# A two-layer encoder step: the RWKV-7 state scan woven over three chunks with half-height operands, and the channel mixer run in two halves with split weights

## The chip, the core and the metric

The program runs on one core of a Trainium2 chip, as one launch. The metric is the device time of an execution in microseconds (us). The kernel before was timed three times: 4548.41 us in the median, 4545.41 to 4553.81 us in all.

A core has five engines with a queue each. TensorE (PE) multiplies matrices into eight PSUM banks, and its weight loads are shown as PEld. VectorE (DVE) and ScalarE (ACT) read PSUM and SBUF. GpSimd (POOL) and SyncE (SP) mainly start transfers here. Order between engines is kept by semaphores that the kernel sets and waits for by hand.

## The reference

Two layers are applied to 1024 prompt tokens and to 64 sample tokens. Layer 0 mixes by a gated convolution and forgetting attention, layer 1 by RWKV-7. After each stands the same channel mixer. What the change touches is the mixer and the state scan, which stand in the reference as follows.

```python
def swiglu(x, w_gate, w_up, w_down):                 # 1024 -> 2816 -> 1024
    return (jax.nn.silu(x @ w_gate) * (x @ w_up)) @ w_down

    def step(S, inp):                                # RWKV-7, 16 heads, state 64 x 64 per head
        r_t, w_t, k_t, v_t, kk_t, b_t = inp
        sa = jnp.einsum('bhvk,bhk->bhv', S, -kk_t)
        S = S * w_t[:, :, None, :] + sa[..., None] * b_t[:, :, None, :] + v_t[..., None] * k_t[:, :, None, :]
        return S, jnp.einsum('bhvk,bhk->bhv', S, r_t)
...
    S_fin, o = lax.scan(step, wkv_prev.astype(f32), xs)
```

All of it is float32.

## The kernel before

**Layout.** Activations lie feature-major: a tile of 128 features by 1092 tokens (1024 prompt, 64 sample, 4 of padding), eight tiles for the 1024 features. A dense product is made in units of one output tile. A unit goes over the tiles of the contraction, and for each over three pieces of 364 tokens, into one of two sets of three PSUM banks.

**Two kinds of unit.** `unit` (L356, matmul at L369) multiplies float32 by float32. `split_unit` (L377, matmul at L390) has each operand as a rounded upper part and a rest, both in the type float32r, and adds three products (upper times upper, upper times rest, rest times upper). DVE makes the upper part of a weight chunk and its rest in `split_chunk` (L1264 and L1265). The profile shows a float32 matmul as two MATMUL records, a float32r matmul as one.

**The channel mixer.** For each of the 22 hidden tiles there is a gate unit and an up unit, all as `split_unit`. ACT takes the gate through silu (L1006), and DVE multiplies with up (L1459) into `B`. Then the down product has eight `unit`s over 22 tiles of `B` in float32. ACT copies each out (L983) and squares it, DVE sums the squares (L1239), and the next norm starts with `sums` (L403). Weights come through four slots `W` that SP fills.

**The scan.** The 1024 steps are made in 16 chunks of 64 tokens and a 17th chunk for the sample group, with the 16 heads as eight pairs. A pair has its two heads on the partition halves 0 to 63 and 64 to 127; the pairs are two groups g of four. Of each chunk PE makes, in this order of dependence: Gram products (`gram`, L683); turned keys and values (`token_major`, L697); the turned strict part (`turn_n`, L714); a triangular inverse M in five levels, each of a turned M (L741), Y (L747) and Z (L767); from the old state the right side P1 (`state_and_values`, L723 and L725); the solution U = M P1 (L783); outputs from U and the old state (L790 and L792); and the new state (L797). `chunk` (L729) does a chunk's inverse and products one after the other, and puts the next chunk's Gram products and turns between its levels. Two buffers `u` alternate, and a loop body holds two chunks, eight times. Before the loop and before the sample chunk, `full_clock` (L705) runs matmuls whose results nobody reads.

**Zero blocks.** The state `ST` and the matrix `Ms` of a pair are kept as 128 by 128 with two diagonal 64 by 64 blocks and zeros beside them, and the turned values in `ZA` twice, so that L725 and L792 contract over all 128 partitions and add the zeros in. The turn of M at L741 is one 128 by 128 transpose for a pair. The products at L747, L767 and L783 are 64 by 64 for each head, on the partition half of the head. In the rows of the profile, `128*64` is the weight tile: contracted partitions by output partitions.

**Order.** PE runs its queue in the order of the code. DVE and ACT evict in orders written to match (`chunk` at L1623 and L1159). GpSimd loads a chunk (L1879), doubles two of its parts (L1882, L1883) and tells PE by `z_dup`. `lend_h` (L1786) stores the residual stream, which the mixer's inputs overwrite, and brings it back during the down product.

Of the kernel before, what the change touches and what calls it, by code (L numbers as in the profile page):

```python
# [21 lines left out]
F32R = mybir.dt.float32r  # L22
# [6 lines left out]
P = 128  # L29
D = 1024  # L30
KT = D // P
# [26 lines left out]
SLOT = HALF * P  # L58

MIXER = 4 * (NF // 2) + 2 * KT + 2 * KT  # L60
# [66 lines left out]
def build_trunk(nc, I, O, stop=99):  # L127
    ctx = ExitStack()
    with ctx:
# [11 lines left out]
        with ExitStack() as rounded:  # L141
            Hr, Ar, Br, Wr, TMr = (rounded.enter_context(nc.sbuf_tensor(n, shape, F32R)) for n, shape in (
                ("H_r", [P, KT, T]), ("A_r", [P, KT, T]), ("B_r", [P, NF, T]), ("W_r", [P, SLOTS, SLOT]),
                ("TM_r", [P, 4, T])))
# [3 lines left out]
        W = sb("W", [P, SLOTS, SLOT])  # L148
        TM = sb("TM", [P, 4, T])
        cst = sb("cst", [P, NCST])  # L150
# [24 lines left out]
                 "mixer": (TMr[:, 2, 0:KT * P], TMr[:, 3, 0:KT * P])}  # L175
# [7 lines left out]
        def enter(t, stage):  # L183
# [29 lines left out]
        Z = [[Bf[:, 4608 * u + 1536 * j:4608 * u + 1536 * j + 1536].rearrange("p (a n) -> p a n", a=NPAIR)  # L213
              for j in range(3)] for u in range(2)]
        BK, UV, BKUV, Gs, Ms, AB = [], [], [], [], [], []
        o_ = 9 * T
        for _ in range(2):
            BK.append(Bf[:, o_:o_ + NPAIR * P].rearrange("p (a n) -> p a n", a=NPAIR))
            UV.append(Bf[:, o_ + NPAIR * P:o_ + 2 * NPAIR * P].rearrange("p (a n) -> p a n", a=NPAIR))
            BKUV.append(Bf[:, o_:o_ + 2 * NPAIR * P].rearrange("p (j a n) -> p a j n", j=2, a=NPAIR))  # L220
            o_ += 2 * NPAIR * P
            for part, w_ in ((Gs, 2 * P), (AB, C), (Ms, P)):
                part.append(Bf[:, o_:o_ + NPAIR * w_].rearrange("p (a n) -> p a n", a=NPAIR))
                o_ += NPAIR * w_
        P1 = Bf[:, o_:o_ + NPAIR * C].rearrange("p (a n) -> p a n", a=NPAIR)
        assert o_ + NPAIR * C <= NF * T
        ST = Tf[:, 0:NPAIR * P].rearrange("p (a n) -> p a n", a=NPAIR)
        MT, Y = (Tf[:, NPAIR * (P + C * j):NPAIR * (P + C * j + C)].rearrange("p (a n) -> p a n", a=NPAIR)
                 for j in range(2))

# [18 lines left out]
        def pset(s):  # L249
# [8 lines left out]
        d_h = scratch("d_h", [P, KT, T])  # L258
        d_bk = scratch("d_bk", [NPAIR, P, (NCHUNK + 1) * P])
# [12 lines left out]
                 "z_done", "c_done", "c_ready", "c_u", "c_st", "c_in", "chunk_done", "st_ready", "state_in", "state_out", "pa_done", "pb_done",  # L272
                 "o_all", "l_in", "l_out", "dve_p", "act_p", "pool_p", "gn_ready"]
# [10 lines left out]
        def _(sp):  # L284
# [28 lines left out]
            def channel_mixer(l):  # L313
                with t.loop(NF // 2, chunk=4) as i:
                    for j in range(4):
                        chunk(I["wgu"][l, bass.ds(i * 4 + j, 1)].rearrange("a p n -> (a p) n"), KT * P)
                with t.loop(KT // 2, chunk=4) as i:
                    for j in range(4):
                        chunk(I["wdown"][l, bass.ds(i * 4 + j, 1)].rearrange("a p n -> (a p) n"), SLOT)

# [28 lines left out]
        def _(pe):  # L349
# [27 lines left out]
            def split_unit(xh, xl, cols=P, arriving=False):  # L377

                s, mm, rd = t.unit()
                pe.wait_ge(S[f"read{s}"], t.val(f"read{s}", -1))  # L380
                slot, _ = t.chunk()
                t.up("w_used")
                pe.wait_ge(S["wl_ready"], t.up("wl_ready"))
                wh, wl = wh_of(t), Wr[:, slot, 0:KT * P]
                for j in range(KT):
                    if arriving:
                        pe.wait_ge(S["xl_ready"], t.up("xl_ready"))
                    for n, (w, x) in enumerate(((wh, xh), (wh, xl), (wl, xh))):
                        for c in range(NCH):
                            ins = nc.tensor.matmul(ps[0:cols, NCH * s + c, 0:CH], w[:, j * cols:(j + 1) * cols],  # L390
                                                   x[j][:, c * CH:(c + 1) * CH],
                                                   start=(j == 0 and n == 0), stop=(j == KT - 1 and n == 2))
                            if j == 0 and n == 0 and c == 0:
                                first_use(ins)
                ins.then_inc(S["mm_done"], 1)
# [196 lines left out]
            def channel_mixer():  # L592
# [6 lines left out]
                split_units(2 * NF, xh, xl)  # L599

                pe.wait_ge(S["read0"], t.val("read0"))
                pe.wait_ge(S["read1"], t.val("read1"))
# [72 lines left out]
            def heads(g):  # L675

                return ((4 * g + a, a, h, slice(C * h, C * h + C)) for a in range(4) for h in range(2))
# [1370 lines left out]
```

## Time and profile before

| What | us |
|---|---|
| median of three runs | 4548.41 |
| the profiled execution, its device time | 4553.29 |
| its span on the core | 4551.7 |
| PE busy | 4088.5 (90%) |
| DVE busy | 1366.7 (30%) |
| ACT busy | 923.0 (20%) |
| POOL busy | 196.6 (4%) |

Busy time is the time in which an engine had at least one instruction under way; overlapping instructions count once. The mean duration of a matmul is longer than its share of the time, since matmuls overlap: what one costs in a full queue is the stretch divided by the count. PEclk is the granted clock of TensorE, 1.00 for 2.4 GHz and 0.50 for 1.2 GHz. In a row of a timeline, what stands in brackets is the idle time ahead of it and who ended it.

### The profile page before, as it was taken

The page shows a single profiled execution, that of the slowest core. Times are in us where ns is not written, and L with a number is a line of the kernel's source. Part 1 is how long each engine was busy: PE and PEld are TensorE (multiplying, and loading weights), DVE is VectorE, ACT ScalarE, POOL GpSimd, SP SyncE. Part 2 cuts the span into 40 slices and gives each one's busy share as a digit, 9 for nine tenths or more (in the row PEclk, how much of TensorE's full clock was granted, in tenths as well). Part 3 has the DMA queues.
Part 4 walks back from the last instruction along what each step waited for, and adds up shares of the span by engine and source line. Part 5 has one row for each costly group of instructions (what it writes and reads, how often), then busy time and mean ns, then how long its engine had stood idle before and what let it go on. Part 6 is the DMA issues. An engine that isn't in the chain of part 4 may idle for free.

```text
span 4551.7 us, 62685 instructions
## 1 busy us (share of the span) xinstructions
PE 4088.5 (90%) x26796; PEld 3293.8 (72%) x26796; DVE 1366.7 (30%) x2012; ACT 923.0 (20%) x1386; POOL 196.6 (4%) x329
## 2 busy tenths in 40 slices
PE   7997997889999999887998868888878999999988
PEld 5995665779999766673565547777657999976657
DVE  2133221252222000422103645656565221200042
ACT  2002222220000000214312423334333000000020
POOL 0001000000000000000000211111110000000000
PEclk9995555899999999896998989999988999999999
DMA  2110002211111210002223621111131111121001
GB/s 103 62 42 25 19 18 66 91 68 44 44 44 44 84 34 23 33 30 80 106 76 132 265 94 46 37 37 37 31 138 67 42 46 41 46 82 38 25 32 64
DMA packets 66483, 277.53 MB, mean 61 GB/s; under 512 B 8496, under 2 KB 10816, under 8 KB 62064
## 3 DMA queue, kind: packets, MB, share of 16 engines
q0 software_dynamic: 32576, 151.93, 9.5%
q1 hardware_dynamic: 33728, 122.86, 8.0%
q8 instruction: 155, 2.54, 0.2%
q14 instruction: 24, 0.20, 0.0%
HBM read 207.08 MB, written 67.68 MB: 60 GB/s over the span
## 4 chain that ended last, share of the span: by engine, by line
PE 83%; DVE 9%; issue 3%; ACT 2%; DMA 1%; POOL 0%; SPq 0%; DVEq 0%; ACTq 0%; POOLq 0%
PE ps L390 36%; PE ps L369 24%; PE ps L488 3%; PE ps L511 2%; DVE A L1229 2%; PE ps L747 2%; PE ps L741 2%; PE ps L767 1%; DVE B L1229 1%; DVE B L1636 1%; PE ps L647 1%; PE ps L498 1%; PE ps L403 1%; PE ps L461 1%; DVE A_r L1280 1%
## 5 line engine op out<-in xcount | busy, mean ns | idle before, releaser
L369 PE MATMUL ps<-B,W 128*128 128x364 f32 (+1 forms) x3600 | 1115.2, 472 | 28.4 <-DVE B L1229 24.9
L369 PEld LDWEIGHTS ps<-B,W 128*128 128x128 f32 (+1 forms) x3600 | 683.1, 190 | 455.3 <-issue 31.7
L390 PE MATMUL ps<-A_r,TM_r 128*128 128x364 f32 x2736 | 605.5, 330 | 0.0
L390 PE MATMUL ps<-H_r,W_r 128*128 128x364 f32 (+1 forms) x2616 | 576.7, 329 | 0.0
L390 PE MATMUL ps<-H_r,TM_r 128*128 128x364 f32 x2352 | 521.0, 330 | 18.1 <-DVE A_r L1280 18.1
L390 PEld LDWEIGHTS ps<-A_r,TM_r 128*128 128x128 f32 x2736 | 476.4, 189 | 0.0
L390 PEld LDWEIGHTS ps<-H_r,W_r 128*128 128x128 f32 (+1 forms) x2616 | 453.9, 187 | 1.9
L390 PEld LDWEIGHTS ps<-H_r,TM_r 128*128 128x128 f32 x2352 | 408.3, 188 | 22.5 <-issue 14.5
L1239 DVE TENSOR_TENSOR TM<-TM 128x1092 f32<-128x1092 f32 x28 | 36.3, 1296 | 676.6 <-ACT TM L846 676.6
L1264 DVE CAST TM_r<-W 128x1024 fp32r<-128x1024 f32 x114 | 78.4, 688 | 408.2 <-PE ps L390 388.4
L1459 DVE TENSOR_TENSOR B<-ps,TM 128x1092 f32 (+1 forms) x44 | 57.0, 1296 | 468.9 <-PE ps L390 468.9
L983 ACT ACTIVATE A<-ps 128x1092 f32<-128x1092 f32 x32 | 34.6, 1081 | 791.7 <-PE ps L369 639.6
L1636 DVE COPY_PREDICATED B<-lvl,ps 64x256 f32<-64x256 uint8 x340 | 150.5, 443 | 87.5 <-PE ps L767 82.5
L390 PE MATMUL ps<-B_r,W_r 128*128 128x364 f32 x768 | 171.6, 332 | 0.0
L1143 ACT ACTIVATE TM<-ps 64x256 f32<-64x256 f32 x340 | 128.3, 377 | 199.5 <-PE ps L741 197.5
L741 PE MATMUL ps<-cst,B 128*128 128x128 f32 x680 | 116.8, 297 | 53.2 <-issue 41.1
L390 PE MATMUL ps<-B_r 128*128 128x364 f32 x768 | 151.8, 334 | 13.0 <-DVE B_r L1291 13.0
L421 PE MATMUL ps<-TM,cst 128*128 128x364 f32 x288 | 106.8, 528 | 55.6 <-ACT TM L846 55.6
L1006 ACT ACTIVATE TM<-ps 128x1092 f32<-128x1092 f32 x44 | 47.7, 1084 | 475.1 <-PE ps L390 474.9
L390 PEld LDWEIGHTS ps<-B_r 128*128 128x128 f32 x768 | 133.5, 192 | 14.2 <-issue 14.2
L1265 DVE TENSOR_TENSOR W_r<-W,TM_r 128x1024 fp32r<-128x1024 f32 x114 | 139.7, 1226 | 3.9
L390 PEld LDWEIGHTS ps<-B_r,W_r 128*128 128x128 f32 x768 | 135.7, 191 | 0.0
(274 smaller groups left out, 4463.5 us busy)
## 6 DMA issues: line engine op xcount, KB each, us to landing
W<-in_wgu SPq DMA_DIRECT2D x88, 512.0 KB, 3.2
W<-in_wdown SPq DMA_DIRECT2D x32, 704.0 KB, 4.1
W<-in_wrkv SPq DMA_DIRECT2D x24, 512.0 KB, 3.3
d_h<-H POOLq DMA_DIRECT2D x16, 546.0 KB, 3.0
H<-d_h POOLq DMA_DIRECT2D x2, 4368.0 KB, 14.9
d_bk<-A POOLq DMA_DIRECT2D x8, 1088.0 KB, 4.4
d_ar<-A POOLq DMA_DIRECT2D x8, 1088.0 KB, 7.8
B<-d_bk POOLq DMA_DIRECT2D x17, 512.0 KB, 5.3
```

The lines of the kernel that those rows point to most:

```text
L369: ins = nc.tensor.matmul(ps[0:cols, NCH * s + c, 0:CH], W[0:rows, slot, j * cols:(j + 1) * cols], xs[n][0:rows, c * CH:(c + 1) * CH], star ...
L390: ins = nc.tensor.matmul(ps[0:cols, NCH * s + c, 0:CH], w[:, j * cols:(j + 1) * cols], x[j][:, c * CH:(c + 1) * CH], start=(j == 0 and n = ...
L421: ins = nc.tensor.matmul(ps[:, NCH * s + c, 0:CH], k("ones"), TM[:, j % 2, c * CH:(c + 1) * CH], start=(j == 0), stop=(j == KT - 1))
L488: nc.tensor.matmul(st[:, n0 // 512, 0:n1 - n0], Qs[r, P0 + P * qb:P0 + P * qb + P], Ks[r, P0 + n0:P0 + n1], start=True, stop=True)
L511: ins = nc.tensor.matmul(ps[:, 6 + h, 0:C], PT[u % 2][:, P * blk:P * blk + P], VP[b][:, blk, C * h:C * h + C], start=(blk == 0), stop=(blk ...
L741: ins = nc.tensor.transpose(ps[:, 2 * g + 1, P * a:P * a + P], M[:, p, :], k("ident"))
L747: ins = nc.tensor.matmul(ps[r, 2 * g, C * a:C * a + C], AB[u][r, p, :], M[r, p, r], start=True, stop=True)
L1143: ins = nc.scalar.activation(dst[r, 4 * g:4 * g + 4, :], ps[r, bank, :].rearrange("p (a n) -> p a n", a=4)[:, :, r], ACT.Copy)
L1229: return nc.vector.scalar_tensor_tensor(out=out, in0=in0, scalar=scalar, in1=in1, op0=op0, op1=op1)
L1264: step(nc.vector.tensor_copy(wh, w))
L1265: nc.vector.tensor_tensor(Wr[:, slot, 0:n], w, wh, ALU.subtract).then_inc(S["wl_ready"], 1)
L1636: ins = nc.vector.copy_predicated(M[r, 4 * g:4 * g + 4, r], four(lvl[r, l, :]), four_of(2 * g, 1)[r])
```

## The change

**The mixer** goes twice over half of the hidden tiles (11 of 22): gate and up for these, then their part of the down product. A hidden tile is split into an upper part (ACT copy) and a rest (DVE subtraction), and the down weights are split by DVE as the others are, in chunks of six and five tiles. The down product is thus made by `split_unit`. The first half's result goes through `TM` to HBM (`d_y`); GpSimd brings it back into `A`, and DVE adds the second half's to it.

**The scan** keeps `ST`, `Ms` and their partners as 64 columns for each pair, without zeros; the second product of the old state contracts over 64 partitions. One pass of the new `chunk(c)` makes the inverse of chunk c+1, the products of chunk c, and the Gram products and turns of chunk c+2, in one woven order. M and the strict part are turned by 64 by 64 matmuls with the identity. Setting M to the identity moves from DVE to GpSimd. The loop body holds four chunks, three times; chunks 12 to 15 are written out behind it.

```diff
-            def split_unit(xh, xl, cols=P, arriving=False):
+            def split_unit(xh, xl, cols=P, arriving=False, chunks=(KT,), mids=False):
...
+                        if mids:
+                            pe.wait_ge(S["mid_split"], t.up("mid_split"))
...
-                mid = [B[:, j, :] for j in range(NF)]
-                with t.loop(KT // 2, chunk=4, w_used=4, mm_done=2, read0=1, read1=1, w0=16, w1=16, w2=16, w3=16):
+                for half in range(2):
...
+                    mh, ml = ([Br[:, HALF * o + j, :] for j in range(HALF)] for o in range(2))
                     for j in range(2):
-                        unit([HALF, HALF], mid)
+                        split_unit(mh, ml, chunks=DOWN, mids=(j == 0))
...
+                    nc.vector.tensor_tensor(c3(TM[:, j, :]), pset(s), c3(TM[:, j, :]), ALU.mult).then_inc(S[f"read{s}"], 1)
...
+                    dve.wait_ge(S["mid_hi"], t.up("mid_hi"))
...
+                    nc.vector.tensor_tensor(lo, TM[:, j, :], hi, ALU.subtract).then_inc(S["mid_split"], 1)
...
+                            nc.vector.tensor_tensor(c3(A[:, m, :]), pset(s), c3(A[:, m, :]), ALU.add).then_inc(S[f"read{s}"], 1)
...
-                            if h:
-                                ins = nc.tensor.transpose(ps[:, 2 * g + 1, P * a:P * a + P], M[:, p, :], k("ident"))
+                    ins = nc.tensor.matmul(ps[r, MT_BANK, 256 * g + C * a:256 * g + C * a + C], Ms[c % 2][r, p, :],
+                                           k("ident")[r, r], start=True, stop=True)
...
-                    nc.tensor.matmul(ps[r, 2 * g + 1, o:o + C], G[:, p, P * h + C - C * h:P * h + P - C * h],
-                                     uv[:, p, r], start=True, stop=False, skip_group_check=True)
-                    ins = nc.tensor.matmul(ps[r, 2 * g + 1, o:o + C], ZA[:, p, C:2 * C],
-                                           ST[:, p, r], start=False, stop=True, skip_group_check=True)
+                    nc.tensor.matmul(pu(g, a, r), Gs[c % 2][:, p, o:o + C], UV[c % 2][:, p, r],
+                                     start=True, stop=False, skip_group_check=True)
+                    ins = nc.tensor.matmul(pu(g, a, r), ZA[c % 4][r, p, C:2 * C], ST[r, p, :],
+                                           start=False, stop=True, skip_group_check=True)
...
+            def chunk(c, prepare=True):
+
+                n = c + 1
+                m_and_y(n, 0, 0)
+                turn_n(n, 1)
+                from_state(c, 0)
+                m_and_y(n, 0, 1)
+                z(0, 0)
+                from_state(c, 1)
+                z(0, 1)
+                m_and_y(n, 1, 0)
+                solve(c, 0)
+                m_and_y(n, 1, 1)
+                z(1, 0)
+                solve(c, 1)
+                token_major(n, 0)
+                z(1, 1)
+                m_and_y(n, 2, 0)
+                outputs(c, 0)
+                m_and_y(n, 2, 1)
+                z(2, 0)
+                to_state(c, 0)
+                token_major(n, 1)
...
-            with t.loop(NCHUNK // 2, **per):
-                chunk(0)
-                chunk(1)
-            full_clock(11)
-            pe.wait_ge(S["state_in"], 32)
-            chunk(0, more=False)
+                for c in range(4):
+                    chunk(c)
+            for c in range(12, NCHUNK):
+                chunk(c, prepare=c + 2 <= NCHUNK)
```

On PE, the down product of the mixer was one run of float32 matmuls, 66 for each output tile. In the kernel before it reads:

```order
L369 MATMUL ps<-B,W 128x364 x66
L359 REGISTER_ALU
L369 MATMUL ps<-B,W 128x364 x33
L366 REGISTER_ALU
L369 MATMUL ps<-B,W 128x364 x33
```

The 66 are 22 hidden tiles by three pieces of tokens, in one unit. In the changed kernel PE comes from the last up unit of a half (`H_r`, `W_r`) to the down product; `DW_r` holds the upper part of the down weights, `B_r` both parts of the hidden tiles:

```order
L408 MATMUL ps<-A_r,TM_r 128x364 x3
L408 MATMUL ps<-H_r,W_r 128x364 x3
L101 REGISTER_ALU
L101 COMPARE_AND_BRANCH
L408 MATMUL ps<-B_r,DW_r 128x364 x6
L408 MATMUL ps<-B_r,W_r 128x364 x3
```

Each hidden tile and output tile had three matmuls of float32 and has nine of float32r; nothing of another kind stands between.

The second place is PE in the scan, where the right side P1 is made from the old state. In the kernel before, group 0 of a chunk begins, after Y of the inverse's first level (L747), with pairs of L723 and L725, both of which contract 128 partitions:

```order
L741 MATMUL ps<-cst,B 128x128 x4
L747 MATMUL ps<-B 64x64 x8
L735 REGISTER_ALU
L741 MATMUL ps<-cst,B 128x128 x4
L747 MATMUL ps<-B 64x64 x8
L760 ISA
L723 MATMUL ps<-B 64x64
L725 MATMUL ps<-TM,B 64x64
```

L723 gives the part of the chunk's values, L725 that of the old state. In the changed kernel L765 turns M, L773 makes Y and L742 turns the strict part. L797 contracts 128 partitions and L799 contracts 64:

```order
L773 MATMUL ps<-B 64x64 x8
L709 REGISTER_ALU
L737 REGISTER_ALU
L742 MATMUL ps<-cst,B 64x64 x8
L793 ISA
L797 MATMUL ps<-B 64x64
L799 MATMUL ps<-TM,B 64x64
```

The pairs stand as before, eight for a group, but the two matmuls of a pair now have weight tiles of different height. The outputs (L820 and L822 for L790 and L792) change in the same way.

The third place is DVE around the fourth level of a chunk's inverse. In the kernel before it takes Z of that level (L1636), then group 0 of the next chunk's Gram products (L1615, L1619), then Y and Z of the last level:

```order
L1636 COPY_PREDICATED B<-lvl,ps 64x4x64 x4
L1641 ISA
L1610 ISA
L1615 COPY_PREDICATED B<-lvl,ps 64x4x64 x2
L1619 TENSOR_TENSOR B<-ps,cst 128x4x128 x2
L1629 REGISTER_ALU
L1630 COPY TM<-ps 128x256
L1629 REGISTER_ALU
L1630 COPY TM<-ps 128x256
L1636 COPY_PREDICATED B<-lvl,ps 64x4x64 x4
```

The last level's Z (the last row) follows both copies of Y at once. In the changed kernel L1775 copies Y, L1780 takes Z into M, L1801 takes the Gram products of chunk c+2, and L1810 and L1812 make the new state of chunk c:

```order
L1780 COPY_PREDICATED B<-lvl,ps 128x256
L1774 REGISTER_ALU
L1775 COPY TM<-ps 128x256
L1801 TENSOR_TENSOR B<-ps,cst 128x4x128
L1809 REGISTER_ALU
L1810 TENSOR_TENSOR TM<-ps,TM 128x256
L1812 ISA
L1812 TENSOR_TENSOR TM<-TM,eLC 128x256
L1774 REGISTER_ALU
L1775 COPY TM<-ps 128x256
L1801 TENSOR_TENSOR B<-ps,cst 128x4x128
L1780 COPY_PREDICATED B<-lvl,ps 128x256
```

The state's two instructions, which stood behind all levels, now stand between the two copies of Y, as the Gram products do, and Z is taken by one instruction for a group in place of two.

## Rows read from the trace of the kernel before

**Rows 1.** The chain that ended last, by engine: shares of the span.
```profile
PE 83%; DVE 9%; issue 3%; ACT 2%; DMA 1%; POOL 0%; SPq 0%; DVEq 0%; ACTq 0%; POOLq 0%
```

**Rows 2.** Stretches: busy us (count) of PE, PEld, DVE, ACT, POOL; PEclk, DMA, GB/s.
```profile
1100.00:1500.00 400.00, 400.00 (x2408) 400.00 (x2408) 85.55 (x85) 29.89 (x26) 0.00 (x0) 1.00 0.14 46
1600.00:1800.00 200.00, 200.00 (x656) 124.25 (x655) 6.48 (x5) 10.96 (x10) 0.00 (x0) 1.00 0.10 32
2762.29:3189.96 427.67, 366.76 (x7488) 312.71 (x7489) 255.54 (x576) 169.96 (x432) 45.43 (x61) 0.95 0.15 39
```

**Rows 3.** Timeline, PE at both ends of layer 0's down product: start, us, what.
```profile
1520.43 39.88 PE L369 MATMUL ps<-B,W 128*128 128x364 f32 x124 [1.76 <-DVE B L1459]
...
1848.99 1.58 PE L403 MATMUL ps<-TM,cst 128*128 128x364 f32 x2 [3.65 <-DVE TM L1239]
```

**Rows 4.** Groups by line, 1100 to 1500, DVE and ACT: count, busy, mean, idle.
```profile
L1265 DVE TENSOR_TENSOR W_r<-W,TM_r 128x1024 fp32r<-128x1024 f32 x34 | 41.7, 1226 | 1.2
L1264 DVE CAST TM_r<-W 128x1024 fp32r<-128x1024 f32 x34 | 23.4, 688 | 147.1 <-PE ps L390 147.1
L1459 DVE TENSOR_TENSOR B<-ps,TM 128x1092 f32 x16 | 20.7, 1296 | 162.7 <-PE ps L390 162.7
L1006 ACT ACTIVATE TM<-ps 128x1092 f32<-128x1092 f32 x17 | 18.4, 1084 | 172.7 <-PE ps L390 172.6
```

**Rows 5.** The page's DMA issues: the residual stream brought back.
```profile
H<-d_h POOLq DMA_DIRECT2D x2, 4368.0 KB, 14.9
```

**Rows 6.** Timeline, PE in one chunk around Z of the first level.
```profile
2942.24 0.34 PE L723 MATMUL ps<-B 128*64 128x64 f32 x4
...
2942.47 0.34 PE L723 MATMUL ps<-B 128*64 128x64 f32 x4
...
2942.70 0.22 PE L725 MATMUL ps<-TM,B 128*64 128x64 f32 x1
2942.85 1.15 PE L767 MATMUL ps<-TM 64*64 64x64 f32 x32
2943.78 0.22 PE L767 MATMUL ps<-TM 64*64 64x64 f32 x2
2943.93 0.34 PE L723 MATMUL ps<-B 128*64 128x64 f32 x4
```

**Rows 7.** The chain in order of time, two pieces: start, us, what.
```profile
2880.44 1.09 PE ps L683 x16
...
2891.87 0.72 PE ps L697 x16
```

**Rows 8.** Timeline, PE where three chunks begin; first and third follow a branch.
```profile
2762.29 1.09 PE L741 MATMUL ps<-cst,B 128*128 128x128 f32 x4 [4.87 <-issue]
2797.30 0.63 PE L741 MATMUL ps<-cst,B 128*128 128x128 f32 x4 [0.88 <-issue]
2834.03 1.09 PE L741 MATMUL ps<-cst,B 128*128 128x128 f32 x4 [5.15 <-issue]
```

**Rows 9.** Groups by line in 2720 to 3180, DVE evictions of the scan.
```profile
L1636 DVE COPY_PREDICATED B<-lvl,ps 64x256 f32<-64x256 uint8 x261 | 115.5, 443 | 68.1 <-PE ps L767 64.3
L1630 DVE COPY TM<-ps 128x256 f32<-128x256 f32 x130 | 52.6, 421 | 75.8 <-PE ps L747 75.6
L1619 DVE TENSOR_TENSOR B<-ps,cst 128x512 f32<-128x512 f32 x52 | 33.5, 686 | 0.8
```

**Rows 10.** Timeline, PE: start of the scan, before the sample chunk, behind the scan.
```profile
2677.96 6.10 PE L705 MATMUL ps<-cst 128*128 128x512 f32 x10 [31.60 <-POOL B L1883]
...
3258.46 9.70 PE L705 MATMUL ps<-cst 128*128 128x512 f32 x22 [1.17 <-DVE TM L1648]
...
3296.95 3.91 PE L403 MATMUL ps<-A,cst 128*128 128x364 f32 x12 [1.00 <-issue]
```

**Rows 11.** Stretches as in Rows 2: behind a branch, and one thinly used.
```profile
2904.40:2909.90 5.50, 5.38 (x57) 4.32 (x57) 0.85 (x2) 1.51 (x4) 0.37 (x1) 0.51 0.77 229
...
1892.00:1902.00 10.00, 7.18 (x39) 5.97 (x38) 10.00 (x9) 4.46 (x4) 0.00 (x0) 1.00 0.00 0
```

More of the change, by code:

```diff
@@ L823, in mean @@
+            for g in range(2):
+                await_("c_in")
+            pe.wait_ge(S["oo_read"], t.val("oo_read", 1))
             def mean(i):
@@ new lines, in channel_mixer @@
+                for half in range(2):
+                    if half:
+                        for j in range(2):
+                            act.wait_ge(S[f"y_out{j}"], t.val(f"y_out{j}"))
+                    mid_tiles(None, 0, 0, first=True)
+                    with t.loop(HALF // 2, mm_done=4, read0=2, read1=2, mid_ready=2, mid_hi=2) as i:
+                        for j in range(2):
+                            mid_tiles(i, 1 - j, 1 + j)
+                    if half == 0:
+                        for j in range(KT):
+                            s, mm, rd = t.unit()
+                            act.wait_ge(S["mm_done"], mm)
+                            if j < 2:
+                                act.wait_ge(S["mid_split"], t.val("mid_ready"))
+                            else:
+                                act.wait_ge(S[f"y_out{j % 2}"], t.val(f"y_out{j % 2}"))
+                            nc.scalar.activation(c3(TM[:, j % 2, :]), pset(s), ACT.Copy).then_inc(S[f"read{s}"], 1)
+                            t.up(f"y_out{j % 2}", 16)
@@ L1009, in channel_mixer @@
+                act.wait_ge(S["mid_split"], t.val("mid_ready"))
+                log_and_exp()
+                for j in range(KT):
+                    s, mm, rd = t.unit()
+                    act.wait_ge(S[f"read{s}"], rd)
+                    square(A[:, j, :])
                 post_and_pre()
@@ L1183, in _ @@
             act.wait_ge(S["st_ready"], 1)
+            act.sem_inc(S["oo_read"], 1)
+            for g in range(2):
+                turned_n(0, g)
             for g in range(2):
                 token_major(0, g)
[L1186 to L1190 removed]
+            for l in range(NL):
+                for g in range(2):
+                    turned_m(g)
@@ new lines, in _ @@
+            turned_n(1, 0)
+            with t.loop(3, t_done=8 * NL, n_done=8, tok_done=8, a_done=8, u_done=8, oo_done=8) as i:
+                for c in range(4):
+                    chunk(c, i * (4 * C) + (P0 + C * c))
+            for c in range(12, NCHUNK):
+                chunk(c, P0 + C * c, prepare=c + 2 <= NCHUNK)
+            for g in range(2):
+                from_state(g)
+            for g in range(2):
+                solved(NCHUNK, g)
+            for g in range(2):
+                outputs(g, S0)
@@ L1583, in _ @@
             for u in range(2):
[L1584 removed]
+                nc.vector.memset(ZV[u], 0.0)
             for c in (0, S0 - PAD):
@@ L1667, in mean @@
+            with t.loop(3, g_done=8, m_init=4, y_done=8 * NL, z_done=8 * NL, st_done=8, st_read=8) as i:
+                for c in range(4):
+                    chunk(c, bass.ds(i * 4 + c, 1))
+            for c in range(12, NCHUNK):
+                chunk(c, slice(c, c + 1), prepare=c + 2 <= NCHUNK)
+            for g in range(2):
+                new_state(slice(NCHUNK, NCHUNK + 1), g)
             def mean(i):
@@ new lines, in _ @@
+            init_m(0)
+            init_m(1)
+            double_chunk(0)
+            double_chunk(1)
+            pool.wait_ge(S["tok_done"], t.up("tok_done", 2))
+            load_chunk(2, 2)
+            double_chunk(2)
+            with t.loop(3, u_done=8, tok_done=8, zi0=96, zi1=96) as i:
+                for c in range(4):
+                    chunk(c, i * 4 + c)
+            for c in range(12, NCHUNK):
+                chunk(c, c, prepare=c + 2 <= NCHUNK, load=c + 3 <= NCHUNK)
+            pool.wait_ge(S["c_in"], 2 + 2 * NCHUNK)
```

772 lines of the change are left out of this document (444 added, 328 removed).

## The prediction

> **What bounds the kernel now.** I read the chain that ended last first: 83% of the span lies on PE, 9% on DVE [rows 1]. So a stage's time is PE's queue, except where PE waits, and I took stage by stage the price of a matmul from the stretches. In gate and up PE is busy all the time at full clock: 2408 records in 400 us are 166.1 ns for a float32r matmul of 364 columns. In the down product it is as full: 656 records in 200 us, 304.9 ns, and a float32 matmul is two records [rows 2]. In the scan PE is busy 366.8 of 427.7 us, at a mean clock of 0.95 [rows 2]: there the sum needs both the prices and the waits. That stretch is 12 chunks, so 35.64 us each. The scan as a whole runs from 2677.96 to 3296.95, 619 us [rows 10].
>
> **The mixer.** In a layer the down product takes from 1520.43 to 3.65 us ahead of 1848.99, 324.9 us [rows 3]. It becomes 8 output tiles x 22 hidden tiles x 9 matmuls = 1584, at 166.1 ns 263.1 us. I take the price from gate and up, as form, columns and engine are those. Saved: 61.8 us; with the steady 304.9 ns for its 1056 records it would be 58.9. I take 59.5, for two layers 119.
>
> What the edit adds lies on DVE, ACT and the queues. Splitting a down chunk costs DVE 6/8 or 5/8 of 688 + 1226 ns [rows 4], 2.6 us for the two chunks of an output tile, which occupies PE for 99 x 0.166 = 16.4 us: hidden six times over. A hidden tile adds an ACT copy (about 1.08 us, as the silu) and a DVE subtraction (about 1.30) behind the multiplication [rows 4]; behind these stand the next weight splits (1.9 us each) of a gate unit and an up unit of 72 x 0.166 = 12.0 us. That is 1.3 + 1.1 + 1.3 + 1.9 = 5.6 us from the end of one up unit, before the weights of the next up unit, which are due after 12: hidden. At the turn to the down product PE now waits for hidden tiles one by one, and the last comes eleventh, 3.7 us after the up unit and 15 us before its turn. So the wait of 1.76 us there goes too, 3.5 us in two layers [rows 3]. The first half's result goes out during its eight tiles and comes back during the second half's (132 us); the residual stream, as large, takes 14.9 us [rows 5]. Behind the last tile DVE's addition replaces an ACT copy: 0.2 us more, twice. Mixer in all: -122 us. If a cover fails, it fails as a wait of some 4 us at one of six turns (into a down product four times, between the halves twice): at most 24 us.
>
> **The scan: prices.** On one side of a change of weight tile, PE runs like this: 4 + 4 records of 128 by 64 from 2942.24 to 2942.47, so 8 in 0.235 us, or 59 ns from start to start in each of two output halves that run side by side. The 32 records of 64 by 64 from 2942.85 to 2943.93 are 30 ns each, beside the change [rows 6]. At the change itself the last start is at 2942.70 and the next at 2942.85, and again 2943.78 and 2943.93: 0.15 us each time [rows 6]. The second stands in the code without any wait. So a change of the tile's height costs 0.12 us over the 0.03, and it also ends the running side by side of the halves.
>
> The Trainium skill, "TensorEngine Tiling (Array Packing)", Tiling Modes, says that a change of the tiling mode, other than a change of the tile, lets the engine drain. The 0.15 us agree with it. By this rule the new pairs would drain twice each, and the sum is the forecast below; by its opposite the sum is that of the first rival.
>
> **The scan: a chunk.** The new order changes the tile's height inside every pair for P1 and for the outputs. I count 8 pairs x 2 groups x 2 products = 32 pairs, each two runs of two records, so 64 runs; a run costs 59 ns to its second record and 150 ns to the next run: 0.208 x 64 = 13.3 us. Run side by side without changes the same 128 records would cost 128 x 0.0294 = 3.8 us. No row of this trace shows an alternation that short. The bounds are 3.8 us (no drain) and 13.3; I take 13.3, since the nearest rows are two changes without a wait and both show 0.15.
>
> The rest of a chunk on PE: 272 matmuls of 64 by 64 (five levels of 16 for the turned M, 16 for Y and 16 for Z, 16 to solve, 16 to turn the strict part), 544 records x 30 ns = 16.3 us. New state: 32 x 29 ns = 0.9. Gram: two of 1.09, turned keys and values two of 0.72 [rows 7], with their changes in: 3.6. Some 12 other changes: 1.4. Sum 35.5 us, 26.0 without the drain.
>
> Waits: nearly every eviction (0.42 to 0.69 us [rows 9]) now lies beside the other chunk's products. One remains. In the fourth level DVE does Gram products and the new state between the two copies of Y; I add up in its new order: Z taken, Y 0.42, mask 0.69, state 0.42 + 0.1 + 0.42, Y 0.42, mask 0.69 [rows 9], and PE's second Gram product, which needs that bank, stands about 1.2 us. The first products of the next chunk stand 0.3 us for the last mask. So 1.5 us, and a chunk takes 37.1 us.
>
> Before, a chunk without a branch of the loop took 2834.03 - 5.15 + 0.88 - 2797.30 = 32.5 us [rows 8]. The two chunks of an iteration took 71.7, so a branch costs 6.5 us: some 4 us of standing, then half clock, 0.51 in the stretch behind it [rows 11]. There were seven branches back, now two.
>
> **The scan: its sum.** Start: the dummy matmuls 6.1 [rows 10], Gram products and turns of chunk 0 one after the other some 10, its inverse without cover some 23.5 (five levels of 3.2, two Gram products, DVE between them): 40. Then 16 x 37.1 = 594, two branches 13. End: dummy matmuls 9.7 [rows 10], and for the sample chunk the products alone: 13.3 + 1.9 for solving and state + 3 of waits: 28. In all 675, 56 more than 619. GpSimd starts about 2 us earlier, as two DVE settings of M ahead of it are gone.
>
> **The sum.** -122 + 56 - 2 = -68 us. The profiled execution took 4553.3, which gives 4485; it lay 4.9 over the median, a tenth of a percent, which I leave in the range.
>
> **The rivals.** (1) No drain, or a part: short runs on different heights pass each other, as the output halves do. A chunk then takes 26.0 us and more waits, as less covers them: 29. The scan is 40 + 464 + 13 + 21 = 538, 81 less than before; the total 4553 - 122 - 81 - 2 = 4348. With half the price of a change, 4417. For it: two records of different halves start together in the dense rows; against it: both changes in [rows 6] stop both halves. (2) The clock falls, and the kernel is slower than before. If the runs that stop and start leave PE at half clock, the work there takes about 1.7 times as long (L741 1.09 against 0.63 [rows 8]). It needs 68 us to eat the gain: 68/0.7 = 97 us of scan work at half clock, 2.6 chunks' worth of 16. With half the work of the scan at half clock: 300 x 0.7 = 210 us, 4695. For it: behind the branches the clock stood at 0.51. Against it: there PE had stood idle before, and with PE busy 7.2 of 10 us the clock held at 1.00 [rows 11]; the dense levels between lie above that. (3) The mixer's gain doesn't come, since DVE, with splits, products and sums, holds PE up: by the sums above DVE has 2.6 us of work in 16.4 and about 6.5 in 24. At a wait of 4 us for each of 32 output tiles of both layers it would be 4485 + 128 = 4613; nothing in the rows points there.
>
> **How the numbers follow.** The forecast has 0.60, with 4450 to 4525 of its own (a chunk 1.5 us less or 2 us more). Rival 1 has 0.25, most of it between 4340 and 4420. Rival 2 has 0.08, and rival 3 with others that take the gain 0.07. The range of 4345 to 4530 holds the forecast and most of rival 1, and leaves both slower cases out. No change is within 0.2%, 9 us, about what this kernel's runs can tell. Faster: 0.59 + 0.25 + 0.04 = 0.88; same 0.02; slower 0.10.
>
> **What would show it.** In the profile after: the down product's groups at about 166 ns a record and 263 us for both halves of a layer, with no wait at the turn; if it shows waits for DVE, the mixer's step is wrong. In the scan: chunks 37 us apart; L797 with L799 and L820 with L822 about 3.3 us for a group of eight pairs, starts 0.15 us apart at each change. If a group takes about 1 us, the drain is the wrong step and the time is near 4350. PEclk near 1.00 in the scan but behind two branches; 0.5 elsewhere would be rival 2. The wait of PE's second Gram product (L727) for DVE is about 1.2 us. The prediction is wrong if the scan is shorter than before.

## The result: slower by about one percent

The changed kernel takes 4593.88 us in the median of three runs (4591.48 to 4606.13). Against the kernel before this is a ratio of 1.0105, with a 95% interval of 1.0074 to 1.0137. The forecast was 4485 us, with a range of 4345 to 4530: the time lies above the range, and the sign is the other one.

The two profiled executions have spans of 4551.7 and 4592.3 us, 40.6 apart. By stages:

| Stage | before | after | difference | forecast |
|---|---|---|---|---|
| layer 0's mixer, from the sums of the norm before it to the end of its down product | 949.7 to 1845.3 | 946.5 to 1779.0 | -63.2 | -61 |
| scan, first dummy matmul to the sums behind it | 2677.96 to 3296.95 | 2610.61 to 3398.63 | +169.0 | +56 |
| all behind the scan, with layer 1's mixer | 1254.8 | 1193.7 | -61.1 | -61 |
| the rest | | | -4.2 | -2 |

The mixer gave what was forecast. The scan lost three times as much as forecast.

### The profile page after: what moved, and what is told of

It reads as the page before. It is cut to its first block, busy times and chain, and to the rows that moved or that the text cites. A ratio compares the mean times of both kernels' runs of the same rounds, so it can differ in the third digit from the quotient of the medians.

```text
span 4592.3 us, 70027 instructions
## 1 busy us (share of the span) xinstructions
PE 4188.7 (91%) x30300; PEld 3611.7 (79%) x30300; DVE 1410.0 (31%) x1926; ACT 870.7 (19%) x1206; POOL 221.5 (5%) x375
## 3 DMA queue, kind: packets, MB, share of 16 engines
q0 software_dynamic: 37136, 169.82, 10.4%
## 4 chain that ended last, share of the span: by engine, by line
PE 86%; DVE 8%; ACT 2%; issue 2%; DMA 1%; POOL 0%; SPq 0%; DVEq 0%; ACTq 0%; POOLq 0%
PE ps L408 48%; PE ps L382 10%; PE ps L507 3%; PE ps L530 2%; DVE A L1370 2%; PE ps L783 2%; PE ps L773 2%; PE ps L765 2%; PE ps L797 2%; PE ps L799 2%; PE ps L820 2%; PE ps L822 2%; PE ps L422 1%; DVE B L1370 1%; PE ps L675 1%
## 5 line engine op out<-in xcount | busy, mean ns | idle before, releaser
L382 PE MATMUL ps<-B,W 128*128 128x364 f32 (+1 forms) x1488 | 467.9, 475 | 24.9 <-DVE B L1370 24.9
L382 PEld LDWEIGHTS ps<-B,W 128*128 128x128 f32 (+1 forms) x1488 | 281.4, 190 | 206.9 <-issue 27.1
L408 PE MATMUL ps<-B_r,DW_r 128*128 128x364 f32 x2112 | 408.9, 329 | 0.0
L408 PE MATMUL ps<-B_r,W_r 128*128 128x364 f32 x1824 | 405.0, 330 | 0.0
L408 PEld LDWEIGHTS ps<-B_r,DW_r 128*128 128x128 f32 x2112 | 358.8, 188 | 0.0
L408 PEld LDWEIGHTS ps<-B_r,W_r 128*128 128x128 f32 x1824 | 319.6, 190 | 0.0
L1775 DVE COPY TM<-ps 128x256 f32<-128x256 f32 x170 | 72.0, 423 | 326.2 <-PE ps L773 325.4
L765 PE MATMUL ps<-cst,B 64*64 64x64 f32 x2720 | 140.1, 241 | 10.5 <-issue 6.7
L773 PE MATMUL ps<-B 64*64 64x64 f32 x2720 | 138.3, 241 | 4.0 <-ACT B L1261 4.0
L440 PEld LDWEIGHTS ps<-TM,cst 128*128 128x128 f32 x288 | 59.9, 215 | 104.1 <-issue 65.1
```

The lines of the kernel that those rows point to most:

```text
L382: ins = nc.tensor.matmul(ps[0:cols, NCH * s + c, 0:CH], W[0:rows, slot, j * cols:(j + 1) * cols], xs[n][0:rows, c * CH:(c + 1) * CH], star ...
L440: ins = nc.tensor.matmul(ps[:, NCH * s + c, 0:CH], k("ones"), TM[:, j % 2, c * CH:(c + 1) * CH], start=(j == 0), stop=(j == KT - 1))
L765: ins = nc.tensor.matmul(ps[r, MT_BANK, 256 * g + C * a:256 * g + C * a + C], Ms[c % 2][r, p, :], k("ident")[r, r], start=True, stop=True)
L773: ins = nc.tensor.matmul(ps[r, g, C * a:C * a + C], AB[c % 2][r, p, :], Ms[c % 2][r, p, :], start=True, stop=True)
```

## The profile after

The chain of the changed kernel, by engine. Beside [rows 1], PE has a larger share and the standing called issue a smaller one.

```profile
PE 86%; DVE 8%; ACT 2%; issue 2%; DMA 1%; POOL 0%; SPq 0%; DVEq 0%; ACTq 0%; POOLq 0%
```

Stretches of the changed kernel, with the columns of [rows 2]: a piece of the down product, the whole scan, five chunks without a branch, and two pieces of three microseconds in one chunk.

```profile
1252.00:1382.00 130.00, 130.00 (x783) 130.00 (x782) 25.61 (x34) 8.71 (x8) 3.73 (x7) 1.00 0.24 78
...
2610.61:3398.63 788.02, 749.80 (x13089) 638.03 (x13089) 241.89 (x544) 164.81 (x408) 68.51 (x95) 0.87 0.11 28
...
3055.05:3276.91 221.86, 215.45 (x3840) 185.62 (x3841) 70.81 (x161) 48.46 (x121) 22.06 (x30) 0.87 0.12 32
...
2876.00:2879.00 3.00, 3.00 (x25) 2.19 (x24) 0.00 (x0) 0.10 (x1) 0.00 (x0) 1.00 0.02 5
2879.50:2882.50 3.00, 3.00 (x52) 2.88 (x52) 0.42 (x1) 0.77 (x2) 0.00 (x0) 0.50 0.00 0
```

The first row is the mixer's price: 783 records in 130 us are 166.0 ns. The third gives the chunk: 221.86 / 5 = 44.4 us, at a mean clock of 0.87. The last two are what the forecast lacked. In the stretch of alternating products PE counts as busy all the time, with 25 records in 3 us; right behind it the granted clock is 0.50, and the dense products that stand there pay for it. Over the whole scan the mean is 0.87, so some 205 of its 788 us ran at half clock; a piece of the old scan had a mean of 0.95 [rows 2].

PE at both ends of the first half's down product, and at the end of the second half's, from the timeline:

```profile
1251.44 0.66 PE L408 MATMUL ps<-H_r,W_r 128*128 128x364 f32 x3
1251.94 1.14 PE L408 MATMUL ps<-B_r,DW_r 128*128 128x364 f32 x6
...
1383.26 0.66 PE L408 MATMUL ps<-B_r,W_r 128*128 128x364 f32 x3
1383.76 0.66 PE L408 MATMUL ps<-H_r,TM_r 128*128 128x364 f32 x3
...
1782.99 3.29 PE L422 MATMUL ps<-TM,cst 128*128 128x364 f32 x6 [3.99 <-DVE TM L1379]
```

PE goes into the down product and out of it without a pause: 131.8 us for the first half, 132.0 for the second, which starts at 1647.02. The 1.76 us of [rows 3] are gone, and the wait behind the last tile is 3.99 us instead of 3.65.

PE in one chunk of the scan, from the timeline: P1 of group 0, the dense products behind it, P1 of group 1, and the dense products behind the outputs of group 0.

```profile
2875.61 0.33 PE L797 MATMUL ps<-B 128*64 128x64 f32 x2
2875.87 0.32 PE L799 MATMUL ps<-TM,B 64*64 64x64 f32 x2
2876.13 0.33 PE L797 MATMUL ps<-B 128*64 128x64 f32 x2
...
2879.63 1.05 PE L765 MATMUL ps<-cst,B 64*64 64x64 f32 x14
...
2880.49 1.05 PE L773 MATMUL ps<-B 64*64 64x64 f32 x14
...
2882.43 0.47 PE L797 MATMUL ps<-B 128*64 128x64 f32 x2
2882.83 0.33 PE L799 MATMUL ps<-TM,B 64*64 64x64 f32 x2
2883.09 0.33 PE L797 MATMUL ps<-B 128*64 128x64 f32 x2
...
2898.08 0.62 PE L765 MATMUL ps<-cst,B 64*64 64x64 f32 x14
```

Two single records, from a narrower stretch: the second one of the first run, and the first one of the next.

```profile
2875.72 0.22 PE L797 MATMUL ps<-B 128*64 128x64 f32 x1
2875.87 0.27 PE L799 MATMUL ps<-TM,B 64*64 64x64 f32 x1
```

A run of two records takes 0.257 us to the next run (2875.61 to 2876.13 is two): 0.11 to its second record and 0.15 from there to the next run. At half clock it takes 0.40 us (2882.43 to 2882.83). The 64 by 64 products at L765 and L773 need 53 ns each at half clock, where [rows 6] have 30. The clock doesn't fall behind every group. Over the five chunks the dense products stand at half clock behind all ten groups of P1, but behind only two of the ten groups of outputs; behind the others, as in the row at 2898.08, they need 29 ns.

The waits of PE in the scan, from the view of waits: line, who was waited for, us in total, times, longest.

```profile
PE ps L727 <- DVE B L1801: 15.4, 16, 2.5
...
PE ps L765 <- issue: 6.7, 2, 3.5
```

The wait at L727 is the one that was forecast, 0.9 us per chunk instead of 1.2. Two branches are left, at 3.5 and 3.3 us.

## The experiments

Two theories were set against each other. The height theory: the scan loses by the changes of the weight tile's height inside each pair, with what they do to the clock. The order theory: the three-deep order itself, its waits and its 48 more matmuls per chunk are dear. All times are medians against the kernel before on the same chip.

### The change cut in two

**The mixer alone, on the old scan.** 

> The kernel before with the change's mixer alone; the scan is the old one. Height theory (the loss lies in the scan, in the changes of the weight tile's height): between the two profiles the scan starts 67 us earlier and the part behind it is 61 us shorter, so about 4548 - 126 = 4422 us, with the scan at its 619 us. Rival (the mixer's buffers, queues or DVE work also slow other stages): the stages outside the two mixers are longer than before, and the time is above 4450.

Measured 4467.64 us, ratio 0.9818 (0.9798 to 0.9838): 45 us less gain than expected, and above the 4450 that the rival had named. The part behind the scan is 1193.3 us long and the scan starts at 2616.8, so both mixers gave their 61 us. The missing time is in the scan, 656.5 us instead of 619.0, though its code is the same. What it hangs on is followed up below.

**The alternation alone, on the old order.**

```diff
-                    ins = nc.tensor.matmul(..., ZA[:, p, C:2 * C], ST[:, p, r], start=False, ...)
+                    ins = nc.tensor.matmul(..., ZA[r, p, C:2 * C], ST[r, p, r], start=False, ...)
...
-                        ins = nc.tensor.matmul(..., ST[:, p, r], ZA[:, p, 0:C], start=False, ...)
+                        ins = nc.tensor.matmul(..., ST[r, p, r], ZA[r, p, 0:C], start=False, ...)
```

> The kernel before, in which only the second products of the old state (L725 and L792) contract over the 64 partitions of their own head instead of over 128 with zeros; the results are the same numbers. Height theory: 64 runs per chunk at 0.257 us instead of 128 records at 0.03 are 12.6 us more, and the granted clock falls in and behind them as in the changed kernel, some 4 us more: 16 to 17 chunks make 4548 + 210 (clock unaffected) to 4548 + 280 (clock too), 4760 to 4830. Rival, order theory (the loss is the price of the three-deep order, its waits and its 48 more matmuls per chunk): 4548, within 10.

Measured 4851.91 us, ratio 1.0663 (1.0641 to 1.0684): 300 us more, 22 beyond the upper figure. Two edited operands, with the same count and order of matmuls, cost the old kernel more than the whole scan change costs. The order theory had said 4548. What the 22 us beyond the height theory are isn't worked out. The timeline of this kernel's PE, in P1 of group 1:

```profile
2861.77 0.33 PE L725 MATMUL ps<-TM,B 64*64 64x64 f32 x2
2862.03 0.33 PE L723 MATMUL ps<-B 128*64 128x64 f32 x2
...
2862.87 0.47 PE L725 MATMUL ps<-TM,B 64*64 64x64 f32 x2
2863.28 0.47 PE L723 MATMUL ps<-B 128*64 128x64 f32 x2
...
2864.08 1.11 PE L741 MATMUL ps<-cst,B 128*128 128x128 f32 x4
```

The same steps of 0.26 us stand here, then of 0.40, and behind them L741 lasts 1.11 us as it did behind a branch [rows 8]. Its whole scan, as a stretch with the columns of [rows 2]:

```profile
2674.80:3598.40 923.60, 854.31 (x10640) 669.89 (x10640) 359.94 (x812) 240.79 (x612) 63.41 (x84) 0.80 0.09 25
```

It takes 923.60 us instead of 619.0, at a mean clock of 0.80, lower than the 0.87 of the changed kernel.

### The alternation taken out of the changed kernel

**At constant height.** L799 and L822 take all 128 partitions.

```diff
-        ... ZA[c % 4][r, p, C:2 * C], ST[r, p, :], start=False, ...
+        ... ZA[c % 4][:, p, C:2 * C], ST[:, p, :], start=False, ...
```

> The changed kernel, in which L799 and L822 contract over all 128 partitions, so that each output also contains the state of the pair's other head, which isn't the reference's result; order, count of matmuls and waits are unchanged, and no pair changes the height. Height theory: the pairs take 3.8 us per chunk instead of 16.4 and the clock stays up: 44.4 - 12.6 - 4 = 28 us per chunk or a little more where DVE or ACT become the bound, 4594 - 16 x 16 = about 4335, between 4320 and 4380. Order theory: within 20 of 4594.

Measured 4359.84 us, ratio 0.958 (0.9562 to 0.9598), with the scan at 549 us. The order theory is out: order, count and waits are those of the changed kernel.

**Eight and eight.** The same edit is made for P1, shown here, and for the outputs.

```diff
-                for p, a, h, r in heads(g):
...
-                    nc.tensor.matmul(pu(g, a, r), ..., start=True, ...)
-                    ins = nc.tensor.matmul(pu(g, a, r), ..., start=False, ...)
+                for b in range(0, 8, 8):
+                    for p, a, h, r in heads(g)[b:b + 8]:
...
+                        nc.tensor.matmul(pu(g, a, r), ..., start=True, ...)
+                    for p, a, h, r in heads(g)[b:b + 8]:
+                        ins = nc.tensor.matmul(pu(g, a, r), ..., start=False, ...)
```

> The changed kernel, in which the eight first products of a group are issued one after the other and then its eight second products, so the height changes once per group instead of at every matmul. Height theory: 28.5 to 30 us per chunk, 4594 - 15 x 16 = about 4350, between 4320 and 4390, and the granted clock near 1.00 in the scan. Order theory: within 20 of 4594. If it is not the height but the sharing of one accumulator by neighbours that costs, this one falls and the one at constant height doesn't.

Measured 4363.99 us, ratio 0.9585 (0.956 to 0.9609). Height decides, not which products share an accumulator. In this run each start in a bank made the pairs ahead of it lose their first products, so these are missing from its sums. The next version differs only in that flag, and keeps them.

**Eight and eight, one start per bank and half.**

```diff
-                                         start=True, stop=False, skip_group_check=True)
+                                         start=(a == 0), stop=False, skip_group_check=True)
```

> The changed kernel with a group's eight first products ahead of its eight second products, as in the run before, but only the first matmul into a bank for each head half begins an accumulation (start), since a later start in the same bank drops what stood there. Height theory: the same time as that run, 4355 to 4370, and it beats both kernels. Order theory: 4594.

Measured 4359.14 us, ratio 0.9573 (0.9557 to 0.9589). It beats both kernels. PE in one of its chunks, and two stretches of the scan of this kernel:

```profile
2969.76 0.69 PE L798 MATMUL ps<-B 128*64 128x64 f32 x16
2970.37 0.68 PE L801 MATMUL ps<-TM,B 64*64 64x64 f32 x16
2970.89 0.63 PE L765 MATMUL ps<-cst,B 64*64 64x64 f32 x16
```

```profile
2613.03:3162.90 549.87, 492.01 (x13088) 450.06 (x13089) 243.47 (x544) 164.91 (x408) 69.64 (x94) 0.97 0.15 41
...
2940.24:3093.94 153.70, 138.35 (x3894) 128.58 (x3891) 71.60 (x160) 49.33 (x122) 22.73 (x30) 1.00 0.17 46
```

P1 of a group takes 1.13 us (2969.76 to 2970.89) where 16 runs at 0.257 took 4.1, five chunks take 153.70 us, 30.7 each, and the clock stays at 1.00 there.

**Pairs of heads: half as many changes.** Blocks of two heads, 32 runs of four records per chunk.

> The changed kernel, in which the first products of a pair's two heads are issued together and then the second products of both: 32 runs of four records per chunk instead of 64 runs of two. If only the count of changes decides, half of the way from 4594 to 4360 is left: about 4477. Height theory with the clock as a separate price: a run of four records lasts about 0.25 us (two halves side by side, 0.1 for the records and 0.15 for the change), 8 us per chunk instead of 16.6; if the granted clock stays at 1.00 the further 4 us per chunk go too and the time is about 4594 - 16 x 12.5 = 4395; if the clock falls as before, about 4594 - 16 x 8.5 = 4458.

Measured 4394.94 us, ratio 0.9649 (0.9632 to 0.9665): the case in which the clock stays up. Its timeline, a stretch of its scan and the whole of it:

```profile
2900.20 0.34 PE L822 MATMUL ps<-B 128*64 128x64 f32 x4
2900.47 0.33 PE L825 MATMUL ps<-B,TM 64*64 64x64 f32 x4
2900.73 0.34 PE L822 MATMUL ps<-B 128*64 128x64 f32 x4
```

```profile
2700.00:3000.00 300.00, 279.66 (x6968) 249.25 (x6966) 129.89 (x290) 88.22 (x219) 40.79 (x54) 0.98 0.16 43
...
2613.53:3204.71 591.18, 547.39 (x13088) 479.54 (x13089) 244.33 (x544) 164.80 (x408) 70.15 (x95) 0.97 0.14 38
```

A run of four records of both halves takes 0.263 us, no more than a run of two records of one half. With half of the changes, 85% of what lies between 4594 and 4359 is won. So the loss is not one price per change: the clock is a second one, and it is not paid here. Its mean over the scan is 0.97, as in the grouped version.

### What is left in the scan

**Two changes fewer per group.** The outputs take the old state's part first, and the new state follows at once. 

> As the grouped version, and the outputs take the old state's part first, so that their 128-high part stands next to the new state's products, which follow at once: two changes of height fewer per group. Height theory: 4 changes per chunk of 0.12 us, 0.5 us per chunk, 8 us in all: about 4352. Rival (PE at 29.5 us per chunk is bound by waits, for DVE's masks and those the trace calls issue, which take the gain up): no difference from the grouped version, within 5.

Measured 4360.56 us, ratio 0.958 (0.9564 to 0.9596), beside the grouped version's 0.9573: no difference. In the view of waits, from 2650 to 3150, PE waits longer for DVE; the grouped version stands first, this one second:

```profile
PE ps L727 <- DVE B L1804: 12.0, 15, 1.1
PE ps L765 <- DVE B L1783: 1.5, 1, 1.5
...
PE ps L727 <- DVE B L1804: 14.6, 15, 1.7
PE ps L765 <- DVE B L1783: 5.5, 12, 1.5
```

These two waits grew by 6.6 us, most of the 8 that were expected as gain.

**No loop.** All 16 chunks written out. 

> The grouped version, with all 16 chunks of the scan written out and no loop. The two branches cost PE 3.2 and 3.1 us of standing and some 2 us of half clock each: if code that runs straight on arrives in time, about 4359 - 10 = 4349. Rival (the short waits that the trace calls issue, inside runs of matmuls at 29.5 us per chunk, show that the code's arrival is at its limit): no gain, 4359 or above.

Measured 4346.05 us, ratio 0.9544 (0.9522 to 0.9565), 13 us less than the grouped version, as forecast for code that arrives in time. The short waits called issue stay, and what they come from isn't shown.

**DVE's order at the fourth level.**

```diff
                     masked(m, 0, 0)
-                new_state(at, 1)
+                    masked(m, 0, 1)
                 take_y(1)
-                if prepare:
-                    masked(m, 0, 1)
+                new_state(at, 1)
```

> The written-out grouped version, in which DVE takes both masks of group 0's Gram products before it copies the second Y, and makes the new state behind that copy. PE's second Gram product stands 0.8 us for these masks in every chunk. Wait theory: that goes, 16 x 0.8 = 12 us, about 4346 - 12 = 4334. Rival (the next wait, for the second Y or for Z, takes its place, or the code's arrival sets the pace): 4346, within 5.

Measured 4334.34 us, ratio 0.9518 (0.9502 to 0.9533), as expected. The intervals of the two ratios overlap; the scan of the profiled execution is 527.7 us instead of 540.7. PE's second Gram product no longer waits for DVE's masks. In the views of waits, the first row is of the written-out version without this edit, the others of this one, where what is left is small and mostly called issue:

```profile
PE ps L727 <- DVE B L1797: 9.6, 13, 0.8
...
PE ps L765 <- issue: 7.3, 12, 1.3
PE ps L773 <- issue: 6.2, 7, 1.8
PE ps L783 <- issue: 4.6, 7, 1.1
PE ps L773 <- ACT B L1260: 4.2, 16, 0.3
```

This is the best version found: 4.8% under the kernel before.

### Why the same scan was longer behind the new mixer

In the run with the mixer alone, PE stands 9.0 to 10.4 us at each of the seven branches, where it stood 4.7 to 5.2 before [rows 8]. One branch of that kernel, from its timeline, and the stretch of that standing:

```profile
2859.76 1.08 PE L767 MATMUL ps<-cst,B 128*128 128x128 f32 x4 [8.95 <-issue]
```

```profile
2852.00:2859.00 7.00, 0.00 (x0) 0.00 (x0) 1.16 (x3) 0.00 (x0) 2.63 (x3) 0.76 0.62 170
```

PE and ACT do nothing, and GpSimd's load of the next chunk keeps the DMA engines busy (0.62). In the kernel before, the same load comes mostly behind the standing (0.77 in [rows 11]); in the standing itself the DMA engines are busy 0.15:

```profile
2829.00:2834.00 5.00, 0.00 (x0) 0.00 (x0) 2.34 (x6) 0.68 (x2) 2.02 (x3) 0.73 0.15 13
```

Two causes were tried: the load (delayed by a wait for PE's first turned M), and the place of the loop in PE's code (moved by increments of an unused semaphore ahead of the scan).

```diff
+                    if u == 0:
+                        pool.wait_ge(S["mt_done"], t.val("mt_done", 1))
                     load_chunk(1 - u, i * 2 + (u + 1))
...
+            for _ in range(64):
+                pe.sem_inc(S["held"], 1)
             pe.wait_ge(S["st_ready"], 1)
```

> The kernel before with the change's mixer alone, in which GpSimd waits with the load that follows the loop's branch until PE has turned the first M of the next chunk (mt_done). Collision theory (at the branch the fetch of code stands behind the 1.3 MB of the load, so PE stands 9 to 10.4 us at each of seven branches where it stood 4.8 in the kernel before): PE stands 3 to 5 us at a branch, and the time is 4468 - 7 x 5 to 6, 4425 to 4433. Rival (the place of the loop's code in memory makes its fetch slower): the branches stay at 9 to 10 us and the time at 4468 or above.

> The run with the late load, and PE increments an unused semaphore 64 times ahead of the scan (while it waits for the first chunk), which moves the scan's loop 64 instructions further on in PE's code. Place theory (what is left of the branch's price, 7.1 to 8.1 us of standing against 4.7 to 5.2 in the kernel before, hangs on where the loop's first instructions lie in PE's code): the standing at a branch changes by more than 1 us in either direction. Rival (it hangs on the other engines' code or on the mixer's buffers): it stays within 0.5 us of 7.3.

> The same with 128 increments. Place theory: the standing at a branch changes by more than 1 us and not by the same amount as with 64. Rival: within 0.5 us of 7.3.

One row of each timeline, in this order, at the same branch:

```profile
2845.26 1.09 PE L767 MATMUL ps<-cst,B 128*128 128x128 f32 x4 [7.49 <-issue]
```

```profile
2848.44 0.82 PE L767 MATMUL ps<-cst,B 128*128 128x128 f32 x4 [4.38 <-issue]
```

```profile
2837.10 1.09 PE L767 MATMUL ps<-cst,B 128*128 128x128 f32 x4 [4.69 <-issue]
```

| Run | standing at a branch, us | scan, us | time, us |
|---|---|---|---|
| mixer alone | 9.0 to 10.4 | 656.5 | 4467.64 |
| load later | 7.1 to 8.1 | 642.8 | 4452.71 (ratio 0.9783, 0.9766 to 0.9799) |
| and 64 instructions further on | 4.2 to 4.7 | 623.3 | 4440.21 (one run) |
| and 128 further on | 4.7 to 4.9 | 621.2 | 4429.80 (one run) |

The load accounts for some 2.2 us at a branch; it was expected to account for all of it, and that was wrong. Instructions put ahead of the scan, which do nothing, take off about 3 more. The place theory expected a change, but also that 128 would act otherwise than 64, and the two differ by 0.4 us only. So it fits the runs that the place of the loop in PE's code decides, but it isn't shown. The last two times are single runs; the standing is nearly the same at all seven branches of each. With the branches at their old price the mixer alone stands at 4430 to 4440, 115 to 125 us below the kernel before, about the 122 that it was forecast to be worth.

## Why the prediction was wrong, point by point

**The mixer: right.** -124 us against -122, at 166 ns a record, without a wait at any turn. Rival 3 did not come. The cover at the turn is 11 us by the prediction's own terms (due after 15, there after 3.7), not 15; it was enough.

**The dear change of height: right.** Each change takes 0.15 us from the last start on one side to the first on the other (2875.72 to 2875.87), as in [rows 6], also where changes follow each other. That PE runs empty in between isn't seen in the rows, which count it as busy. Taking the changes out gave 4359 us; rival 1, the sum without a drain, had said 4348.

**The price of a run: the term that was mis-sized first.** The prediction took "59 ns to its second record and 150 ns to the next run". The 59 ns came from rows in which two halves run side by side [rows 6]. In the alternation the second record starts 0.11 us behind the first: 0.257 us a run, not 0.208. In runs of four, with both halves, the run is no longer than that, so the second half comes for nothing.

**The clock: the step that failed.** Rival 2 was given 0.08, since "with PE busy 7.2 of 10 us the clock held at 1.00" [rows 11] and the dense levels lie above that; on this ground the sum of a chunk has the clock at nothing. The row was read as if busy time said what PE does. In the alternation PE counts as busy 3.00 of 3.00 us, and the clock falls behind it all the same, for a quarter of each chunk (a mean of 0.87 is 26% at half clock). This is rival 2. It put the turn of the sign at 97 us of scan work at half clock. The 205 us at half clock hold, at its 1.7 times, about 120 us of work, more than that. Why the clock falls behind P1 and mostly not behind the outputs is open.

What the parts of a chunk cost, over five chunks without a branch (each matmul counts from its start to the next one's, less PE's waits):

| us per chunk | forecast | changed kernel | grouped version |
|---|---|---|---|
| P1 and outputs | 13.3 | 16.8 | 4.6 |
| the rest of PE's work | 22.2 | 26.3 | 23.0 |
| waits | 1.5 | 1.3 | 3.1 |
| a chunk | 37.1 | 44.4 | 30.7 |

64 runs at 0.257 are 16.4, so 3.1 us more per chunk are the run's price. The clock is 0.4 in the runs and, with the grouped version as what the rest costs at full clock, 26.3 - 23.0 = 3.3 in the rest, 3.7 in all; 0.8 was missing in the sum of the rest. Over 16 chunks this is 50 us for the runs, 59 for the clock and 13 for the rest, less 3 of waits: 119 against the 113 by which the scan missed (first and last chunk are shorter). By these sums neither term alone turns the sign: without the 59 the kernel would take about 4535 us, without the 50 about 4544. The sample chunk alone took 39 us with its dummy matmuls where 28 were forecast, at a mean clock of 0.69:

```profile
3359.50:3398.63 39.13, 36.76 (x220) 24.27 (x215) 2.14 (x5) 3.04 (x8) 0.56 (x2) 0.69 0.04 14
```

**The waits and the branches: right in kind.** One wait for DVE, of 0.9 instead of 1.2 us, and two branches at 3.5 and 3.3 us. The terms of the chunk add up to 37.0, not 37.1, and 71.7 less two chunks of 32.5 leaves 6.7 for a branch, not 6.5; neither matters here.

**The range.** It ended at 4530, since both slower cases were left outside. A run price from rows of another kind and an unseen clock were two doubts of one sign on the same 1024 runs, and they add up.

## What to carry to other kernels

When a matrix is halved to save zeros, look at what follows it in the queue: matmuls of another height one after the other cost 0.26 us a run, whether the run has two records or four, and the zeros they replace cost 30 ns a record. Group matmuls by the shape of their weight tile, eight and eight, before anything else is tuned; then accumulation must begin once for a bank and half. Take the price of a pattern from rows of that pattern or bound it by the slowest reading of the nearest one, and do not take PE's busy share as a sign that the clock will hold.

## What the runs showed of the hardware

- The granted clock fell from 1.00 to 0.50 behind runs of two records that all count as busy (3.00 of 3.00 us), and came back to 1.00 later, chunk after chunk. Its mean over the scan was 0.87, with runs of four or sixteen 0.97.
- A branch of one and the same loop cost 4.2 to 10.4 us of standing, less with 64 or 128 instructions put ahead of the loop and less with the load of 1.3 MB moved away from it. The Trainium skill, "Runtime: NRT & Kernel Launch", Instruction fetch mechanics, says that a taken branch out of the fetched window forces a fetch by DMA before execution goes on. The runs fit that: the standing comes at the branch. They add the two conditions. By that page kernels do better unrolled: here -13 us for two branches.
- A start in a PSUM bank took away what open sums in other columns of the same bank and partitions had: with it in every first product the first products were lost, with one start they were kept. The Trainium skill, "PSUM — Partial Sum Buffer", The four PSUM rules, says so for a bank and the quadrants written, and its idiom (start on the first matmul only) is the one that served.
- Code written out stands in short pauses inside runs of equal matmuls (0.2 to 1.8 us, called issue), some 23 us over the scan of the best version. Whether the arrival of code sets this pace was not tried by itself.
